# Spreading small reads, read-backs and weight loads over the input iterations of a hybrid encoder block on eight cores

## The chip, the cores and the metric

The kernel runs as one program on the 8 cores of one Trainium2 chip. Each core takes one half of one of the four sequences and recomputes what it needs of the other half; no core talks to another. The metric is the time on the device in microseconds of the slowest core. Lower is better.

## What is computed

An encoder block on x (4, 4096, 1024) in float32, with 16 meta tokens put in front (cut to what matters here):

```python
z = rms_norm(h, norm_mix_g)                       # (B, 4112, 1024)
p = z @ w_in                                      # value 512 | gate 512 | ssm_u 512
conv_out = silu(layer_norm(depthwise_conv31(v * sigmoid(gate))))
ssm_out = s5_mixer(ssm_u, ...)                    # 32 groups x 64 complex states, both directions
h = h + concat(conv_out, ssm_out) @ w_out
h = h + square(relu(rms_norm(h, norm_ffn_g) @ w_ff1)) @ w_ff2
out = rms_norm(h, norm_final_g)[:, 16:]
```

## The kernel before, in words

There is no scheduler: each engine's program is written out by hand as a Python function (`tensor_program`, `scalar_program`, `vector_program`, `gpsimd_program`, `sync_program`), and the engines meet in semaphores (`sig` counts up, `at` gives the value to wait for). Each engine works strictly in its written order, SyncE's DMA queue too: SyncE waits for the semaphores of a transfer before it issues it, and all that stands behind it waits as well.

The change lies in the input phase. It handles NT = 33 tiles of 128 positions: tile 0 holds the 32 special positions (meta tokens and their mirror), tiles 1 to 16 the far half in four blocks of four, tiles 17 to 32 the own half. Iteration n does for one tile:

- SyncE: `load(n+4)` into one of four buffers `xt` after z of tile n has been computed (line 1544), and `u_write(n-6)`, the u chunk `ust` to DRAM (line 1555). At n = 10, 14, 18, ... it also reads a whole block of u back in another layout (`u_read`, line 1559; two transfers of 256 KB, one for each 16 partitions). At n = 4, 7, 10, 13 it loads a quarter of the value and gate weights (`wstv_load`, 1 MB, line 1611). At n = 4 it bounces u of the special tokens through DRAM (`special_bounce`): one write, a wait for its landing, eight reads of 4 KB into `usp`.
- ScalarE (ACT): square of tile n+2 with its row sums (`s_sqt` or `s_zt` from `s_xt`, line 666), z of tile n+1 (`s_zt<-s_xt,s_ss`, line 673), the copy of transposed z to `zsl` (line 683), a u chunk (line 689), scaled weights `winu`, `winv`, copies `wb` (line 696).
- GpSimd (POOL): 1/rms of tile n+2 (`rstd`, two small instructions on `ss`, lines 1400 and 1395), which z waits for, and as many steps of the generator `weights()` as the table `W_AT` says. Its first eight steps scale the B matrices (`bt`, `bbar`, `bbf`) and turn a sign of `cmat`; then follow 16 batches of three steps (two products `ct`, one sum `cw`). The rest of the steps runs after the loop.
- TensorE (PE): transposes of z (line 285), a u chunk of 8 matmuls (line 308), transposes of `wsr` (line 325), from n = 23 on the far half's state inputs (`v_far`, line 344, from `uf`).
- VectorE (DVE): the `zsl` copy of even tiles (line 1156), batches of `wsr` (six steps each, table `EARLY`), and later the far half's reduction.

After the input phase come gate and value of the convolution group, `v_own` (reads `uo`), the scans on POOL and DVE, the convolution, the S5 outputs, the output projection and the feed-forward loop, which takes half the time.

Of the kernel before, what the change touches and what calls it, by code (L numbers as in the profile page):

```python
# [17 lines left out]
class Counts:  # L18
# [32 lines left out]
def _emit(nc, known):  # L51
    root = ExitStack()
    K = Counts(nc, root, known)
    sig, at, so_far = K.sig, K.at, K.so_far
# [24 lines left out]
    ssp = {n: nc.dram_tensor("ssp_" + n, [128 * 128], BF16).ap().tensor for n in ("u", "c")}  # L79
# [41 lines left out]
    usp = sm("usp", [128, 32, 4], BF16)  # L121
# [42 lines left out]
    uf = sb("uf", [128, 32, 256], BF16, UF)  # L164
    uo = sb("uo", [128, 32, 260], BF16, UO)
# [92 lines left out]
    def advance(gen, steps):  # L258
        for _ in range(steps):
            next(gen, None)  # L260
# [1132 lines left out]
    def gpsimd_program(G):  # L1393
# [3 lines left out]
        def rstd(n):  # L1397
            nr, s4 = nr_of(n), ss[n % 4]
            G.wait_ge(*at("sq", n))
            G.tensor_scalar(s4[:nr, 2:3], s4[:nr, 0:1], 1e-5, None, op0=ALU.add).then_inc(*sig("rstd", (n, "ms")))  # L1400
            G.wait_ge(*at("rstd", (n, "ms")))
            tt(s4[:nr, 1:2], s4[:nr, 2:3], mhalf[:nr, 0:1], ALU.pow).then_inc(*sig("rstd", n))
# [76 lines left out]
        rstd(0)  # L1479
        rstd(1)  # L1480
        wt = weights()
        W_AT = [2, 2, 2, 2, 2, 2, 1, 2, 1, 2, 1, 2, 1, 2, 1, 2, 1, 2, 1, 2, 2, 2, 1, 2, 1, 0, 0, 2, 1, 2, 1]
        for n in range(NT - 2):
            advance(wt, W_AT[n])
            rstd(n + 2)
# [53 lines left out]
    def sync_program(S):  # L1539
# [14 lines left out]
            S.wait_ge(*at("u_ev", i))  # L1554
            S.dma_start(out=bass.AP(scr["uf" if kind == "far" else "uo"], 512 * b + c * 128 * 2048, [[2048, 128], [1, 512]]), in_=ust[c][:]).then_inc(*sig("uw%d" % c, i, 16))

        def read_back(name, b, dst, done):
            for s in (2 * b, 2 * b + 1):
                S.dma_start(out=dst[16 * s:16 * s + 16, :, :], in_=bass.AP(scr[name], 256 * s, [[2048, 16], [16 * 2048, 32], [1, 256]])).then_inc(*sig(done, b, 16))

        def u_read(kind, b):
            for c in range(4):
                S.wait_ge(*at("uw%d" % c, (0 if kind == "far" else 16) + 4 * b + c))
            if kind == "far":
                if b == 0:
                    S.wait_ge(*at("lam", "powers"))
                    S.wait_ge(*at("bbar", "bf16"))
                read_back("uf", b, uf[:], "uf_in")
            else:
                if b == 0:  # L1570
                    S.wait_ge(*at("wbT", 14))
                read_back("uo", b, uo[:, :, 2:258], "uo_in")

        def special_bounce(name):
            S.dma_start(out=bass.AP(ssp[name], 0, [[128, 128], [1, 128]]), in_=stsp[:].rearrange("p s c k -> p (s c k)")).then_inc(*sig("ssp_w", name, 16))
            usp4 = usp[:].rearrange("p (l c) k -> p l (c k)", c=4)
            S.wait_ge(*at("ssp_w", name))
            for s in range(8):
                S.dma_start(out=usp4[16 * s:16 * s + 16], in_=bass.AP(ssp[name], 16 * s, [[128, 16], [2048, 8], [1, 16]])).then_inc(*sig("usp_in", name, 16))

        def c_write(v):
            kind, b, c = VGC[v]
# [25 lines left out]
        def wstv_load(i):  # L1608
            if i >= 2:
                S.wait_ge(*at("winv", 2 * (i - 2) + 1))  # L1610
            S.dma_start(out=wstv[i % 2][:], in_=w_in_v[:, 2 * i:2 * i + 2, 0:1024]).then_inc(*sig("wstv_in%d" % (i % 2), i, 16))
# [7 lines left out]
        for n in range(NT):  # L1619
            if n + 4 < NT:  # L1620
                load(n + 4)
            if n in (4, 7, 10, 13):
                wstv_load((n - 4) // 3)
            if n == 4:
                S.wait_ge(*at("u_ev", "sp"))
                special_bounce("u")
            if n == 12:
                S.dma_start(out=lnv[:], in_=lnv_d).then_inc(*sig("lnv_in", None, 16))
                S.dma_start(out=blk[:], in_=blk_d).then_inc(*sig("blk_in", None, 16))
            if n >= 10 and (n - 10) % 4 == 0:  # L1630
                b = (n - 10) // 4
                u_read("far" if b < 4 else "own", b % 4)
            if n >= 6:
                u_write(n - 6)
        u_write(27)
# [7 lines left out]
        c_write(2)  # L1643
        S.wait_ge(*at("vgx", 3))
        S.wait_ge(*at("spec_u", 1))
        special_bounce("c")
        for v in range(4, 17):
            c_write(v)
            if VGC[v][1] == 3:
# [2 lines left out]
        for j in range(4):  # L1652
            for gi in range(2):
                S.dma_start(out=bass.AP(srs, (2 * j + gi) * 16 * 496, [[496, 16], [8 * 16 * 496, 4], [1, 496]]),
                            in_=rs[32 * j:32 * j + 16, gi::2, :]).then_inc(*sig("rs_out", None, 16))
# [29 lines left out]
    vector_program(nc.vector)  # L1685
    gpsimd_program(nc.gpsimd)
    sync_program(nc.sync)
    root.close()
    return K.seen
# [93 lines left out]
```

## Time and profile before

| | us |
|---|---|
| median of 3 runs | 874.73 (871.86 to 878.75) |
| profiled execution, its time | 875.58 |
| its span (core 2, the slowest) | 874.3 |
| spans of the eight cores | 861.6 to 874.3 |
| PE busy | 771.1 (88%) |
| DVE busy | 491.7 (56%) |
| POOL busy | 396.7 (45%) |
| ACT busy | 360.8 (41%) |

A profile shows one execution, with the instructions of every core on a common kind of time line that begins at the core's first instruction. The span reaches from there to the last instruction; the time of an execution is a little more. Busy shares are means over stages with different limits: in the feed-forward loop PE is nearly always busy, in the input phase (the first 172 to 176 us on core 2) no engine is.

### The profile page before, as it was taken

The page shows a single profiled execution, that of the slowest core. Times are in us where ns is not written, and L with a number is a line of the kernel's source. Part 1 is how long each engine was busy: PE and PEld are TensorE (multiplying, and loading weights), DVE is VectorE, ACT ScalarE, POOL GpSimd, SP SyncE. Part 2 cuts the span into 40 slices and gives each one's busy share as a digit, 9 for nine tenths or more (in the row PEclk, how much of TensorE's full clock was granted, in tenths as well). Part 3 has the DMA queues.
Part 4 walks back from the last instruction along what each step waited for, and adds up shares of the span by engine and source line. Part 5 has one row for each costly group of instructions (what it writes and reads, how often), then busy time and mean ns, then how long its engine had stood idle before and what let it go on. Part 6 is the DMA issues. An engine that isn't in the chain of part 4 may idle for free.

```text
span 874.3 us, 14888 instructions; the slowest of 8 cores (861.6 to 874.3 us)
## 1 busy us (share of the span) xinstructions
PE 771.1 (88%) x4712; PEld 384.9 (44%) x4712; DVE 491.7 (56%) x935; ACT 360.8 (41%) x589; POOL 396.7 (45%) x432
## 2 busy tenths in 40 slices
PE   0456577789889998999999999999999999999995
PEld 0323334336335575455444444444444444444442
DVE  5736685777889976566453433424344352433676
ACT  5958977734135448666512111121111112111553
POOL 3777894985889825000324233233333333232220
PEclk9979888999999998999999999999999999999998
DMA  8558875872329935992050603206033060230143
GB/s 250 150 163 204 217 170 121 154 103 54 90 71 105 137 79 173 257 254 69 5 94 0 97 1 51 47 1 97 0 39 60 1 97 1 29 68 1 73 169 145
DMA packets 62716, 85.15 MB, mean 97 GB/s; under 512 B 7824, under 2 KB 45840, under 8 KB 62640
## 3 DMA queue, kind: packets, MB, share of 16 engines
q1 hardware_dynamic: 46512, 60.93, 29.0%
q0 software_dynamic: 14544, 19.79, 14.6%
q10 hardware_dynamic: 1584, 3.48, 1.0%
q8 instruction: 40, 0.66, 0.3%
q14 instruction: 36, 0.29, 0.1%
HBM read 85.56 MB, written 18.40 MB: 119 GB/s over the span
## 4 chain that ended last, share of the span: by engine, by line
PE 66%; POOL 9%; ACT 8%; issue 7%; DMA 5%; DVE 3%; SPq 2%; ACTq 0%; POOLq 0%; DVEq 0%
PE p_pb L573 25%; PE p_pb L560 25%; PE p_pb L533 6%; DMA s_xt<-xl 3%; PE p_pb L308 2%; ACT s_zt L673 2%; POOL s_yv L1515 1%; PE p_pb L388 1%; PE p_pb L430 1%; POOL s_pst L1320 1%; PE p_pb L440 1%; PE p_pb L441 1%; PE p_pb L285 1%; POOL s_vo L1383 1%; PE p_pb L542 1%
## 5 line engine op out<-in xcount | busy, mean ns | idle before, releaser
L890 DVE TENSOR_TENSOR s_h<-s_h,p_pb 128x512 f32<-128x512 f32 x280 | 189.7, 686 | 247.8 <-PE p_pb L573 246.7
L1395 POOL TENSOR_TENSOR s_hid<-s_rl 128x512 bf16<-128x512 f32 x128 | 132.3, 1039 | 318.9 <-ACT s_rl L858 318.9
L560 PE MATMUL p_pb<-s_zf,s_w1c 128*128 128x512 bf16 x1024 | 226.4, 379 | 0.0
L573 PE MATMUL p_pb<-s_w2c,s_hid 128*128 128x512 bf16 x1024 | 226.2, 379 | 0.0
L858 ACT ACTIVATE s_rl<-p_pb 128x512 f32<-128x512 f32 x128 | 75.9, 596 | 317.2 <-PE p_pb L560 306.5
L573 PEld LDWEIGHTS p_pb<-s_w2c,s_hid 128*128 128x128 bf16 x1024 | 100.1, 98 | 121.0 <-issue 0.6
L560 PEld LDWEIGHTS p_pb<-s_zf,s_w1c 128*128 128x128 bf16 x1024 | 99.9, 98 | 120.2
L285 PE MATMUL p_pb<-s_ident,s_zt 128*128 128x128 bf16 (+1 forms) x264 | 24.6, 249 | 65.3 <-ACT s_zt L673 65.2
L308 PE MATMUL p_pb<-s_zsl,s_winu 128*128 128x512 bf16 x256 | 70.9, 429 | 1.2 <-DVE s_zsl L1156 1.2
L388 PE MATMUL p_pb<-s_zsl,s_winv 128*128 128x512 bf16 x256 | 56.5, 379 | 5.1 <-DVE s_usc L1098 4.5
L285 PEld LDWEIGHTS p_pb<-s_ident,s_zt 128*128 128x128 bf16 (+1 forms) x264 | 18.9, 112 | 75.0 <-issue 74.5
L388 PEld LDWEIGHTS p_pb<-s_zsl,s_winv 128*128 128x128 bf16 x256 | 24.5, 98 | 36.3 <-issue 8.0
L308 PEld LDWEIGHTS p_pb<-s_zsl,s_winu 128*128 128x128 bf16 x256 | 26.6, 109 | 31.4 <-issue 13.0
L1395 POOL TENSOR_TENSOR s_cw<-s_ct,s_ct 128x1088 bf16<-128x1088 f32 x16 | 39.9, 2494 | 0.6
L673 ACT ACTIVATE s_zt<-s_xt,s_ss 128x1024 bf16<-128x1024 f32 (+1 forms) x33 | 37.9, 1149 | 5.0 <-POOL s_ss L1395 5.0
L1395 POOL TENSOR_TENSOR s_ct<-s_pwre,s_cmat 128x1088 f32<-128x1088 f32 x16 | 34.3, 2145 | 4.6 <-ACT s_winu L753 2.5
L1395 POOL TENSOR_TENSOR s_ct<-s_pwim,s_cmat 128x1088 f32<-128x1088 f32 x16 | 34.3, 2145 | 0.0
L533 PE MATMUL p_pb<-s_wout,s_mixc 128*128 128x512 bf16 x128 | 33.0, 379 | 0.7 <-DMA s_mixc<-scr_yc 0.7
L890 DVE TENSOR_TENSOR s_zf<-p_pb,s_pv 128x1024 bf16<-128x1024 bf16 x16 | 19.6, 1224 | 24.7 <-PE p_pb L542 24.7
L533 PE MATMUL p_pb<-s_wout,s_mixs 128*128 128x512 bf16 x128 | 32.8, 379 | 0.0
L890 DVE TENSOR_TENSOR s_wsr<-p_pb,s_wt 128x512 bf16<-128x512 f32 x32 | 20.7, 682 | 11.9 <-PE p_pb L325 11.9
L708 ACT ACTIVATE s_sgt<-p_pb 128x512 f32<-128x512 f32 (+1 forms) x16 | 9.2, 577 | 43.8 <-PE p_pb L388 43.8
(203 smaller groups left out, 982.6 us busy)
## 6 DMA issues: line engine op xcount, KB each, us to landing
s_xt<-xl SPq DMA_DIRECT2D x32, 512.0 KB, 6.0
s_h<-xl SPq DMA_DIRECT2D x16, 512.0 KB, 14.0
s_w1c<-w_ff POOLq DMA_DIRECT2D x8, 1024.0 KB, 12.3
s_w2c<-w_ff POOLq DMA_DIRECT2D x8, 1024.0 KB, 11.9
out<-s_h SPq DMA_DIRECT2D x15, 512.0 KB, 2.6
s_wstv<-w_in SPq DMA_DIRECT2D x4, 1024.0 KB, 9.6
s_kf<-scr_rs SPq DMA_DIRECT2D x8, 384.0 KB, 17.4
s_wstu<-w_in SPq DMA_DIRECT2D x4, 512.0 KB, 11.6
```

The source lines that it names most:

```text
L285: i = T.transpose(pbv[:, k * 128:k * 128 + nr], ZT[n % 2][:nr, k * 128:(k + 1) * 128], ident[:nr, :nr])
L308: mm = T.matmul(pb[i % 2][:], winu[:, k, c * 128:(c + 1) * 128], zrhs(kind, b, k), start=(k == 0), stop=(k == 7))
L388: mm = T.matmul(pb[VGB[v][half]][:, cols], winv[:, k, (1 - half) * 512 + cc * 128:(1 - half) * 512 + (cc + 1) * 128], zrhs(kind, b, k), st ...
L430: mm = T.matmul(pb[i % 2][:, 256 * dg:256 * dg + 256], cdb[q % 3][:, g % 4, 8 * d:8 * d + 8, :], uc[:, g, d:d + 256], start=(d == 0), stop ...
L533: mm = T.matmul(pb[OPB[t % 3][half]][:, :], src[:, k % 4, t * 128:(t + 1) * 128], wout[:, k, half * 512:(half + 1) * 512], start=(k == 4), ...
L560: mm = T.matmul(pb[f][:, :], w1c[fc % 2][:, k, f * 128:(f + 1) * 128], zf[:, k, b * 512:(b + 1) * 512], start=(k == 0), stop=(k == 7))
L573: mm = T.matmul(pb[4 + n % 4][:, :], hid[step % 2][:, f, ti * 128:(ti + 1) * 128], w2c[fc % 2][:, f, half * 512:(half + 1) * 512], start=f ...
L673: A.activation(ZT[n % 2][:nr, :], XT[n % 4][:nr, :], AF.Identity, scale=ss[n % 4][:nr, 1:2]).then_inc(*sig("z", n))
L708: A.activation(sgt_of(v)[:, 0:n], pb[VGB[v][0]][:, 0:n], AF.Sigmoid).then_inc(*sig("sg", v))
L858: A.activation(rl[f % 2][:], pb[f][:, :], AF.Relu).then_inc(*sig("relu", (step, f)))
L890: return V.tensor_tensor(o, a, b, op=op)
L1395: return G.tensor_tensor(o, a, b, op=op)
```

## The change

Four things are moved, all in the input phase; no instruction that computes is added or taken away.

- `special_bounce` is cut into `special_write` (at n = 5 instead of 4) and `special_read`, one read at each of n = 13 to 20, with the wait for the write's landing at n = 13. For the second bounce ("c", after the phase) the order is as before.
- The weight loads `wstv` stand at n = 3, 5, 10, 13 instead of 4, 7, 10, 13.
- The read-backs of far blocks 0 to 2 stand at n = 11/12, 15/16, 19/20, one half at a time, instead of both at 10, 14, 18; block 3 stays whole at 22. The own blocks 0 and 1 stand at n = 28 and 30 instead of 26 and 30; blocks 2 and 3 are unchanged.
- POOL's `W_AT` begins 0, 1, 2, 2, ... instead of 2, 2, 2, ....

```diff
-        W_AT = [2, 2, 2, 2, 2, 2, 1, 2, 1, 2, 1, 2, 1, 2, 1, 2, 1, 2, 1, 2, 2, 2, 1, 2, 1, 0, 0, 2, 1, 2, 1]
+        W_AT = [0, 1, 2, 2, 2, 2, 2, 2, 2, 2, 2, 2, 1, 2, 1, 2, 1, 2, 1, 2, 2, 2, 1, 2, 1, 0, 0, 2, 1, 2, 1]
...
-        def special_bounce(name):
+        def special_write(name):
             S.dma_start(out=bass.AP(ssp[name], 0, [[128, 128], [1, 128]]), in_=stsp[:].rearrange("p s c k -> p (s c k)")).then_inc(*sig("ssp_w", name, 16))
-            usp4 = usp[:].rearrange("p (l c) k -> p l (c k)", c=4)
-            S.wait_ge(*at("ssp_w", name))
-            for s in range(8):
-                S.dma_start(out=usp4[16 * s:16 * s + 16], in_=bass.AP(ssp[name], 16 * s, [[128, 16], [2048, 8], [1, 16]])).then_inc(*sig("usp_in", name, 16))
+
+        def special_read(name, s):
+            S.dma_start(out=usp[:].rearrange("p (l c) k -> p l (c k)", c=4)[16 * s:16 * s + 16],
+                        in_=bass.AP(ssp[name], 16 * s, [[128, 16], [2048, 8], [1, 16]])).then_inc(*sig("usp_in", name, 16))
...
-            if n in (4, 7, 10, 13):
-                wstv_load((n - 4) // 3)
-            if n == 4:
+            if n in (3, 5, 10, 13):
+                wstv_load((3, 5, 10, 13).index(n))
+            if n == 5:
                 S.wait_ge(*at("u_ev", "sp"))
-                special_bounce("u")
+                special_write("u")
+            if n == 13:
+                S.wait_ge(*at("ssp_w", "u"))
+            if 13 <= n < 21:
+                special_read("u", n - 13)
...
-            if n >= 10 and (n - 10) % 4 == 0:
-                b = (n - 10) // 4
-                u_read("far" if b < 4 else "own", b % 4)
+            if n in (11, 12, 15, 16, 19, 20):
+                u_read("far", (n - 11) // 4, ((n - 11) % 4,))
+            if n == 22:
+                u_read("far", 3)
+            if n in (28, 30):
+                u_read("own", (n - 28) // 2)
```

SyncE's queue around the special tokens, before; `xt_107` to `xt_110` are the four input buffers, and the load into `xt_108` behind the reads is that of tile 9:

```order
L1550 DMA s_xt_107<-xl 128x1024
L1611 DMA s_wstv_119<-w_in 128x2x1024
L1575 DMA ssp_u<-s_stsp 128x128
L1579 DMA s_usp<-ssp_u 16x8x16 x8
L1550 DMA s_xt_108<-xl 128x1024
L1550 DMA s_xt_109<-xl 128x1024
L1555 DMA scr_uf<-s_ust_121 128x512
L1550 DMA s_xt_110<-xl 128x1024
L1611 DMA s_wstv_120<-w_in 128x2x1024
```

The same place after the change:

```order
L1612 DMA s_wstv_119<-w_in 128x2x1024
L1550 DMA s_xt_107<-xl 128x1024
L1550 DMA s_xt_108<-xl 128x1024
L1612 DMA s_wstv_120<-w_in 128x2x1024
L1576 DMA ssp_u<-s_stsp 128x128
L1550 DMA s_xt_109<-xl 128x1024
L1555 DMA scr_uf<-s_ust_121 128x512
L1550 DMA s_xt_110<-xl 128x1024
```

Between the loads of tiles 8 and 9 (`xt_107`, `xt_108`) nothing stands any more; the second weight load and the special tokens' write stand between tiles 9 and 10.

SyncE's queue at the first read-back, before; the load into `xt_110` is that of tile 15:

```order
L1550 DMA s_xt_109<-xl 128x1024
L1611 DMA s_wstv_119<-w_in 128x2x1024
L1559 DMA s_uf<-scr_uf 16x32x256 x2
L1555 DMA scr_uf<-s_ust_121 128x512
L1550 DMA s_xt_110<-xl 128x1024
L1555 DMA scr_uf<-s_ust_122 128x512
L1550 DMA s_xt_107<-xl 128x1024
```

After the change:

```order
L1550 DMA s_xt_109<-xl 128x1024
L1612 DMA s_wstv_119<-w_in 128x2x1024
L1555 DMA scr_uf<-s_ust_121 128x512
L1550 DMA s_xt_110<-xl 128x1024
L1559 DMA s_uf<-scr_uf 16x32x256
L1555 DMA scr_uf<-s_ust_122 128x512
L1550 DMA s_xt_107<-xl 128x1024
```

The first half of the read-back stands behind the load of tile 15 instead of ahead of it, and ahead of that of tile 16; the second half follows an iteration later.

POOL's order up to the rstd of tile 7 (`ss_58` and the product before it), before; `ct` and `cw` are the steps of a batch:

```order
L1429 TENSOR_SCALAR s_cmat<-s_cmat 128x32x16
L1400 TENSOR_SCALAR s_ss_56<-s_ss_56 128x1
L1395 TENSOR_TENSOR s_ss_56<-s_ss_56,s_mhalf 128x1
L1395 TENSOR_TENSOR s_ct_101<-s_pwre,s_cmat 128x1088
L1395 TENSOR_TENSOR s_ct_102<-s_pwim,s_cmat 128x1088
L1400 TENSOR_SCALAR s_ss_57<-s_ss_57 128x1
L1395 TENSOR_TENSOR s_ss_57<-s_ss_57,s_mhalf 128x1
L1395 TENSOR_TENSOR s_cw<-s_ct_101,s_ct_102 128x4x272
L1395 TENSOR_TENSOR s_ct_101<-s_pwre,s_cmat 128x1088
L1400 TENSOR_SCALAR s_ss_58<-s_ss_58 128x1
```

After the change:

```order
L1400 TENSOR_SCALAR s_ss_57<-s_ss_57 128x1
L1395 TENSOR_TENSOR s_ss_57<-s_ss_57,s_mhalf 128x1
L1429 TENSOR_SCALAR s_cmat<-s_cmat 128x32x16
L1395 TENSOR_TENSOR s_ct_101<-s_pwre,s_cmat 128x1088
L1400 TENSOR_SCALAR s_ss_58<-s_ss_58 128x1
```

Three steps (the second product, the sum and the next batch's first product) stood ahead of tile 7's rstd and follow it now; the sign change of `cmat` has moved from ahead of tile 5's rstd (`ss_56`) to behind tile 6's (`ss_57`).

## Rows read from the trace of the kernel before

**Rows 1.** Spans of three of the cores (span, mean granted TensorE clock).

```profile
core 1: 863.3 us, clock 0.978
core 2: 874.3 us, clock 0.969
core 7: 872.2 us, clock 0.975
```

**Rows 2.** Waits of ACT on core 2, 0 to 172: us, times, longest.

```profile
ACT s_sqt L666 <- DMA s_xt<-xl: 8.4, 2, 5.7
...
ACT s_zt L666 <- DMA s_xt<-xl: 0.5, 1, 0.5
```

**Rows 3.** The same view of core 1.

```profile
ACT s_sqt L666 <- DMA s_xt<-xl: 1.1, 2, 0.6
...
ACT s_zt L666 <- DMA s_xt<-xl: 0.2, 1, 0.2
```

**Rows 4.** Chain of waits of core 2, its DMA pieces: start, us, what.

```profile
36.11 4.64 DMA ssp_u<-s_stsp
...
45.60 6.68 DMA s_xt<-xl
...
75.42 11.58 DMA s_xt<-xl
...
155.02 8.80 DMA s_xt<-xl
```

**Rows 5.** Timeline of ACT, core 2: start, us, instruction, [idle before <- releaser].

```profile
36.79 1.14 ACT L673 ACTIVATE s_zt<-s_xt,s_ss 128x1024 bf16<-128x1024 f32 x1
...
52.48 1.06 ACT L666 ACTIVATE s_sqt<-s_xt 128x1024 bf16<-128x1024 f32 x1 [5.72 <-DMA s_xt<-xl]
...
171.94 1.15 ACT L673 ACTIVATE s_zt<-s_xt,s_ss 128x1024 bf16<-128x1024 f32 x1
```

**Rows 6.** Timeline of SyncE's queue, core 2.

```profile
40.81 4.70 SPq L1579 DMA_DIRECT2D s_usp<-ssp_u  x8
45.60 0.85 SPq L1550 DMA_DIRECT2D s_xt<-xl  x2
...
71.44 1.71 SPq L1559 DMA_DIRECT2D s_uf<-scr_uf  x2
```

**Rows 7.** Timeline of ACT, z of tile 32 on core 1, then core 7.

```profile
160.65 1.15 ACT L673 ACTIVATE s_zt<-s_xt,s_ss 128x1024 bf16<-128x1024 f32 x1
...
165.97 1.15 ACT L673 ACTIVATE s_zt<-s_xt,s_ss 128x1024 bf16<-128x1024 f32 x1
```

**Rows 8.** Line 1579, core 2: issue ns min/median/max, first to last; landing.

```profile
L1579 SPq DMA_DIRECT2D s_usp<-ssp_u x8: 341/430/1475, 40.8 to 45.1; - x8
...
DMA to landing us min/median/max: 1.7/1.9/3.1
```

**Rows 9.** Line 1559 (both kinds of read-back), core 2: issue to landing.

```profile
DMA to landing us min/median/max: 4.6/6.6/13.9
```

**Rows 10.** Timeline of ACT on core 1, three of its waits.

```profile
45.30 1.15 ACT L673 ACTIVATE s_zt<-s_xt,s_ss 128x1024 bf16<-128x1024 f32 x1 [1.03 <-POOL s_ss L1395]
...
76.52 1.06 ACT L666 ACTIVATE s_sqt<-s_xt 128x1024 bf16<-128x1024 f32 x1 [0.47 <-DMA s_xt<-xl]
...
93.35 1.06 ACT L666 ACTIVATE s_sqt<-s_xt 128x1024 bf16<-128x1024 f32 x1 [0.63 <-DMA s_xt<-xl]
```

**Rows 11.** Timeline of POOL on core 1.

```profile
27.41 1.56 POOL L1429 TENSOR_SCALAR s_cmat<-s_cmat 128x512 f32<-128x512 f32 x1
...
33.98 2.15 POOL L1395 TENSOR_TENSOR s_ct<-s_pwre,s_cmat 128x1088 f32<-128x1088 f32 x1 [2.54 <-ACT s_winu L753]
...
38.19 0.23 POOL L1400 TENSOR_SCALAR s_ss<-s_ss 128x1 f32<-128x1 f32 x1
...
39.46 2.49 POOL L1395 TENSOR_TENSOR s_cw<-s_ct,s_ct 128x1088 bf16<-128x1088 f32 x1
...
120.31 0.22 POOL L1400 TENSOR_SCALAR s_ss<-s_ss 128x1 f32<-128x1 f32 x1 [0.47 <-ACT s_zt L666]
```

More of the change, by code:

```diff
@@ L1555, in u_write, with read_back, u_read @@
             S.dma_start(out=bass.AP(scr["uf" if kind == "far" else "uo"], 512 * b + c * 128 * 2048, [[2048, 128], [1, 512]]), in_=ust[c][:]).then_inc(*sig("uw%d" % c, i, 16))
-        def read_back(name, b, dst, done):
-            for s in (2 * b, 2 * b + 1):
+        def read_back(name, b, halves, dst, done):
+            for s in [2 * b + k for k in halves]:
                 S.dma_start(out=dst[16 * s:16 * s + 16, :, :], in_=bass.AP(scr[name], 256 * s, [[2048, 16], [16 * 2048, 32], [1, 256]])).then_inc(*sig(done, b, 16))
-        def u_read(kind, b):
-            for c in range(4):
-                S.wait_ge(*at("uw%d" % c, (0 if kind == "far" else 16) + 4 * b + c))
+        def u_read(kind, b, halves=(0, 1)):
+            if 0 in halves:
+                for c in range(4):
+                    S.wait_ge(*at("uw%d" % c, (0 if kind == "far" else 16) + 4 * b + c))
             if kind == "far":
-                if b == 0:
+                if b == 0 and 0 in halves:
                     S.wait_ge(*at("lam", "powers"))
                     S.wait_ge(*at("bbar", "bf16"))
-                read_back("uf", b, uf[:], "uf_in")
+                read_back("uf", b, halves, uf[:], "uf_in")
             else:
@@ L1571, in u_read @@
                     S.wait_ge(*at("wbT", 14))
-                read_back("uo", b, uo[:, :, 2:258], "uo_in")
-        def special_bounce(name):
+                read_back("uo", b, halves, uo[:, :, 2:258], "uo_in")
+        def special_write(name):
             S.dma_start(out=bass.AP(ssp[name], 0, [[128, 128], [1, 128]]), in_=stsp[:].rearrange("p s c k -> p (s c k)")).then_inc(*sig("ssp_w", name, 16))
-            usp4 = usp[:].rearrange("p (l c) k -> p l (c k)", c=4)
-            S.wait_ge(*at("ssp_w", name))
-            for s in range(8):
-                S.dma_start(out=usp4[16 * s:16 * s + 16], in_=bass.AP(ssp[name], 16 * s, [[128, 16], [2048, 8], [1, 16]])).then_inc(*sig("usp_in", name, 16))
+        def special_read(name, s):
+            S.dma_start(out=usp[:].rearrange("p (l c) k -> p l (c k)", c=4)[16 * s:16 * s + 16],
+                        in_=bass.AP(ssp[name], 16 * s, [[128, 16], [2048, 8], [1, 16]])).then_inc(*sig("usp_in", name, 16))
         def c_write(v):
@@ L1645, in sync_program @@
         S.wait_ge(*at("spec_u", 1))
-        special_bounce("c")
+        special_write("c")
+        S.wait_ge(*at("ssp_w", "c"))
+        for s in range(8):
+            special_read("c", s)
         for v in range(4, 17):
```

## The prediction

> **What bounds the kernel now.** I read the spans of the cores first [rows 1]. The time is that of the slowest core; here core 2 (874.3 us), then core 7 (872.2), while core 1 takes 863.3. All run the same program at nearly the same granted clock, so I asked where they part. The windows and the timeline of ScalarE (ACT) say: in the input phase. The last z activation of that phase (tile 32) starts at 171.94 on core 2 [rows 5], at 165.97 on core 7 and at 160.65 on core 1 [rows 7]. From there to the end it is 702.4, 706.2 and 702.6 us. The rest of the kernel is a nearly constant tail, and a microsecond won before tile 32 on the slowest core is a microsecond of the result, until another core is slowest.
>
> What parts the cores is in the waits of ACT [rows 2, 3]. Core 2 waits 8.4 us in two places for an input tile, core 1 only 1.1 us. The chain of waits of core 2 [rows 4] gives the reason. The special tokens' write takes 4.64 us to land, SyncE stands in its queue until then, issues eight small reads (4.70 us, [rows 6]), and only then, at 45.60, issues the load of tile 9. That load was free to go when z of tile 5 ended, at 36.79+1.15 = 37.94 [rows 5]: 7.7 us late. It lands 6.68 us later, and ACT's square of tile 9 starts at 52.48 after 5.72 us idle [rows 5]. The second wait is for tile 15: its load is issued at 75.42, behind the read-backs of 71.44 [rows 6], and takes 11.58 us [rows 4]. The third piece is tile 31, 8.80 us, behind the own half's first read-back. What waits behind ACT is everything: z feeds the transposes, these the u matmuls and both halves of the zsl copies.
>
> **The change part by part.** The base is core 1, which already runs nearly without the big wait, so it shows in rows what follows on which engine when tile 9 is on time.
>
> *Special tokens.* The write stays (now at n=5); the wait on its landing and the eight reads leave the place between tile 8 and tile 9. On core 2 the load of tile 9 then goes at about 38.0 and, by its own 6.68, lands at about 44.7; by the 11.58 of the slowest load in [rows 4] at 49.6. ACT asks for it at 52.48-5.72 = 46.8, so the low case costs nothing and the high one 2.8. I take nothing, since the high row is a load behind 1 MB of weights and 0.5 MB of reads, and here neither is ahead of it. The eight reads cost SyncE 0.43 us each wherever they stand [rows 8]. Spread, each stands behind the load of its iteration; the next load waits for a z in any case, which comes 3 to 6 us later. The waits ahead of the read at n=13 are long met. Cost 0; if that cover were gone 8 x 0.43 = 3.4 us.
>
> *wstv, four loads of 1 MB.* n=4 and 7 become 3 and 5. The second now stands behind tile 9 and ahead of tile 10. From tile 9's issue to tile 10's landing the queue carries 2 MB. Tile 15's load bounds it, 11.58 us behind 1 MB and more [rows 4]; tile 10, issued at about 41.1 and asked for at about 48.7 (core 1's 45.30 less 1.03, then about 4.4 us of ACT's order), has 7.6. Low 0, high 11.58-7.6 = 4.0. I take 0, because tile 10's queue has no read-backs in short rows in it, which is what separates the 6.68 load from the 11.58 one. This is the least certain zero.
>
> *Read-backs.* Both halves of a far read leave n=10, 14, 18 for single halves at n=11/12, 15/16, 19/20. So tile 15's load is issued before any of the bytes it waited for, instead of behind two reads; two such reads take 6.6 us in the median to land [rows 9]. The wait (0.47 on core 1 [rows 10], 8.4-5.7 = 2.7 on core 2 [rows 2]) goes, and the one at tile 19 (0.63 on core 1 [rows 10]) likewise. A half read now stands ahead of tiles 16, 17, 20 and 21; it is one of the two, so about 3 us in a load's path, against landings that come 3 to 4 us before they are needed. Own block 0 moves from n=26 to 28, behind the last load, so tile 31's 8.80 becomes one of the ordinary landings: core 1 has 0.2 us of wait there, core 2 0.5 [rows 2, 3]. Nobody needs those reads before v_own, which waits for the block 3 read after the phase; that one does not move.
>
> *POOL.* The first steps of its table (2, 2, 2, 2, 2, 2, 1...) become 0, 1, 2, 2...; both sum to 21 over n=0 to 11 and are equal afterwards. Tile 2's rstd is no longer behind the first products, but tile 4's data bounds the stretch up to z of tile 3, so 0. Tile 7's is no longer behind a product, a sum and the next product: ACT's 1.03 us wait on core 1 [rows 10] goes. What is put off must be caught up. On core 1 POOL runs from 33.98 to its wait before 120.31 with almost no idle time [rows 11]. Now it starts the first cw product after tile 6's rstd and after the sign change of cmat. ACT's square of tile 6 begins where POOL is released today, at 33.98, and takes 1.1 us as at 76.52 [rows 10], the rstd about 0.8 (38.19 to 39.46 without the half microsecond that POOL idles in it), the sign change 1.56: 37.4, which is 3.4 later, less the 39.46-38.19 = 1.3 us of rstd and idle time that no longer lie inside. So each rstd from tile 11 on comes 2.1 us later than on core 1 now. Laid beside ACT's order, this leaves z of tile 12 0.5 us, z of tile 17 about 0.6 and z of tile 22 about 0.5 short of the gain they would have; DVE's wsr batches, which follow z of 18, keep theirs.
>
> *Sum on core 1.* 1.03+0.47+0.63+0.18 = 2.3 us of ACT's waits, less about 0.9 lost to POOL (the mean of the three shortfalls is 0.5, and PE's transposes that wait on DVE hide none of it at the end): 1.4 gained, tile 32 at about 159.3. If POOL takes all of it, 0; if none, 2.3.
>
> *Sum on the slow cores.* Their rest beyond core 1 was the late tile 9 and what hung on it, so all arrive at about 159.3: core 2 at 159.3+702.4 = 861.7, core 7 at 159.3+706.2 = 865.5. Core 7 becomes the slowest. The profiled run took 875.58 with a span of 874.3, 1.3 more: 866.8. It lies 0.85 above the median of the runs (874.73), so against that median the forecast is 865.9, rounded **866 us**, 1.0% less.
>
> *A rule against it.* The eight reads are issued from 40.8 to 45.1 and land 1.9 us after their issue in the median, 3.1 at most [rows 8]: they overlap, and the last is in by 48.2. By these rows a single one costs a tile load near it nothing that ACT sees, and the sum has 0 for it. The Trainium skill (DMA: Bandwidth & Descriptors, Specifications) says that pieces under 512 B do not run at line rate, since the engine reads and modifies them; here they are 32 B, and after the change they stand among the tile loads. A strong form of that would put a landing of 1.9 us each into the queue and change the sum by 15 us; it is the third rival.
>
> **The rivals.** *Weights ahead of tile 10 (or POOL) take part of it.* POOL taking the whole gain of core 1, or the 4.0 us above in full: tile 32 at 160.7 to 163.3, so 867.4 to 870. For it: the slow cores are those on which transfers land late in general (core 2's write 4.64). Against: core 1 passes with 1.1 us of waits in all. Chance 0.24.
>
> *Nothing changes.* The slow cores are slow because of others' traffic, and tile 9 then lands late from 38.0 as it did from 45.60. For it: only some cores have it. Against: the load's issue is 7.7 us late by the program's order, whatever the traffic. The result would be within 872 to 877. Chance 0.07.
>
> *Slower: the small reads hold up the tiles behind them.* A queue drained in order lets each of the eight add its 1.9 us landing to the tile load issued next, at n=14 to 21, with a half read's 3 more on four of them. 8x1.9+4x3 = 27 us, less some 3 us of slack once (not each time, since a stream of loads that is the bound stays it): 24, against 9 gained on the slowest core. 866+24 = about 890. It turns the result to slower once all of it passes 9 us, 1.1 us per read. For it: tile 9, right behind the burst, took 6.68 us. Against: the eight took 48.2-40.8 = 7.4 us together, half of what they would have one after the other. Chance 0.07.
>
> The forecast itself, all cores at about 159 and the slowest tail deciding, has 0.62; its own range is 862 (all tails like core 2's, 861.7+1.3-0.85) to 868.
>
> **How the numbers follow.** The range 861.5 to 872.5 holds the forecast and the first rival and leaves out half of each of the others and some spread. About 1% is what a measurement of this kernel can tell from no change; that line is 866.0, right on the forecast. So the main case splits: faster by over 1% 0.48, within 1% 0.44 (the other half, the first rival, most of the second), slower 0.08.
>
> **What would show it.** The load of tile 9 issued near 38 on every core, and ACT's waits for input tiles under 1.5 us on each; z of tile 32 within 157.5 to 161.5 on all eight; ACT's waits for POOL's rstd at tiles 12, 17 and 22 in place of the one at tile 7; the tail unchanged at 700 to 706. The prediction is wrong in its zero on weights if ACT waits at tile 10, in its zero on reads if it waits at 14 to 21, and in its tail if the cores, now in step, take over 706 us after tile 32.

## The result, and the profile after

| | before | after |
|---|---|---|
| median, us | 875.06 (22 runs) | 872.41 (22 runs) |
| ratio, 95% interval | | 0.9965 (0.9954 to 0.9977) |
| profiled execution, time / span of its slowest core | 875.58 / 874.3 | 870.04 / 868.9 |
| tile 32's z, mean of eight cores | 165.5 | 161.7 |
| from there to the end, mean | 702.4 | 703.8 |
| load of tile 9 issued, mean | 44.4 | 38.3 |
| ACT's waits for an input tile, from 26 us to tile 32, mean | 4.7 | 1.0 |

Faster by 0.35%: within 1%, and 6.4 us above the forecast. 872.41 lies just inside the range, whose upper end is 872.5; the likeliest case did not happen.

The time of a run is that of one core of eight, and which one changes from run to run. A finer measure serves below: the mean span of all eight cores over all compared runs of a kernel, with its standard error. (Ratios, mean spans and intervals leave out runs in which the cores of one half of the chip were granted a lower clock and took longer; medians hold all.) It is 868.2 +- 0.1 before and 865.9 +- 0.1 after. The slowest core's span is 873.8 +- 0.2 and 870.3 +- 0.2 in the mean.

Spans by core, kernel after (view of the cores), for [rows 1]:

```profile
core 0: 868.9 us, clock 0.982
core 1: 863.4 us, clock 0.978
core 2: 867.6 us, clock 0.981
...
core 7: 862.9 us, clock 0.979
```

Where [rows 6] had eight reads ahead of tile 9's load, SyncE's queue on core 2 now reads:

```profile
38.76 0.33 SPq L1550 DMA_DIRECT2D s_xt<-xl  x1
39.14 0.43 SPq L1612 DMA_DIRECT2D s_wstv<-w_in  x1
39.66 0.42 SPq L1576 DMA_DIRECT2D ssp_u<-s_stsp  x1
```

The load goes 6.8 us earlier on this core (45.60 before), on all eight between 37.5 and 39.9. ACT's waits on core 2, the view of [rows 2]:

```profile
ACT s_zt L666 <- DMA s_xt<-xl: 5.7, 3, 2.9
...
ACT s_sqt L666 <- DMA s_xt<-xl: 0.7, 2, 0.4
```

The 8.4 us in two places have become 0.7. The first row is mostly from the start (two waits that end by 24.84), but 1.63 us of it stand at the last tile. ACT's timeline, core 2:

```profile
157.64 1.06 ACT L666 ACTIVATE s_zt<-s_xt 128x1024 bf16<-128x1024 f32 x1 [1.63 <-DMA s_xt<-xl]
...
161.90 1.15 ACT L673 ACTIVATE s_zt<-s_xt,s_ss 128x1024 bf16<-128x1024 f32 x1
```

Two things were not forecast. Core 1, the base of my sum, gains nothing (z of tile 32 at 160.65 before [rows 7], 160.55 after). And the tail is no constant: on core 0 it takes 708.0 us.

**Core 1: the gain and where it goes.** ACT's timeline after (z of tile 9, z of tile 12, a copy `wb`, z of tile 13):

```profile
53.84 1.14 ACT L673 ACTIVATE s_zt<-s_xt,s_ss 128x1024 bf16<-128x1024 f32 x1
...
68.38 1.15 ACT L673 ACTIVATE s_zt<-s_xt,s_ss 128x1024 bf16<-128x1024 f32 x1 [0.52 <-POOL s_ss L1395]
...
74.33 1.01 ACT L696 COPY s_wb<-p_pb 128x1024 bf16<-128x1024 bf16 x1 [2.38 <-PE p_pb L325]
...
76.29 1.14 ACT L673 ACTIVATE s_zt<-s_xt,s_ss 128x1024 bf16<-128x1024 f32 x1
```

and before (z of tile 9, the copy, z of tile 13):

```profile
55.15 1.14 ACT L673 ACTIVATE s_zt<-s_xt,s_ss 128x1024 bf16<-128x1024 f32 x1
...
72.96 1.01 ACT L696 COPY s_wb<-p_pb 128x1024 bf16<-128x1024 bf16 x1 [0.84 <-PE p_pb L325]
...
74.92 1.14 ACT L673 ACTIVATE s_zt<-s_xt,s_ss 128x1024 bf16<-128x1024 f32 x1
```

Tile 9's z (first rows) comes 1.3 us earlier, tile 12's (68.38) waits 0.52 us for POOL as I had forecast, and at tile 13 (last rows) the core is 1.4 us behind. The loss is not ACT's half microsecond but what it does to PE. PE's timeline after:

```profile
69.78 0.61 PE L285 MATMUL p_pb<-s_ident,s_zt 128*128 128x128 bf16 x8 [2.35 <-ACT s_zt L673]
70.22 3.39 PE L308 MATMUL p_pb<-s_zsl,s_winu 128*128 128x512 bf16 x8
```

and before:

```profile
69.94 0.61 PE L285 MATMUL p_pb<-s_ident,s_zt 128*128 128x128 bf16 x8 [1.73 <-ACT s_zt L673]
70.39 1.89 PE L308 MATMUL p_pb<-s_zsl,s_winu 128*128 128x512 bf16 x8
```

After 2.35 us of idle time in place of 1.73 the u chunk takes 3.39 us in place of 1.89. The windows view (columns: stretch, length, busy time and count of PE, PEld, DVE, ACT, POOL, then granted clock, DMA share, GB/s) gives the granted clock of that stretch as 0.59, so for most of it the engine is at 1.2 GHz; in the stretch 69.9 to 73.0 before it is 1.00:

```profile
69.80:73.60 3.80, 3.80 (x18) 1.76 (x19) 3.61 (x7) 2.15 (x4) 3.51 (x4) 0.59 1.10 201
```

**Core 0: the tail.** PE's timeline at the start of the output projection, after:

```profile
350.65 0.38 PE L533 MATMUL p_pb<-s_wout,s_mixc 128*128 128x512 bf16 x1 [1.40 <-DMA s_mixc<-scr_yc]
353.98 0.59 PE L533 MATMUL p_pb<-s_wout,s_mixc 128*128 128x512 bf16 x1 [2.95 <-DMA s_mixc<-scr_yc]
354.35 1.91 PE L533 MATMUL p_pb<-s_wout,s_mixs 128*128 128x512 bf16 x4
356.06 1.91 PE L533 MATMUL p_pb<-s_wout,s_mixc 128*128 128x512 bf16 x4
...
365.57 0.61 PE L542 MATMUL p_pb<-s_ident,s_zt 128*128 128x128 bf16 x8
```

and before:

```profile
355.43 0.38 PE L533 MATMUL p_pb<-s_wout,s_mixc 128*128 128x512 bf16 x1 [0.72 <-DMA s_mixc<-scr_yc]
355.64 1.02 PE L533 MATMUL p_pb<-s_wout,s_mixs 128*128 128x512 bf16 x4
...
364.27 0.61 PE L542 MATMUL p_pb<-s_ident,s_zt 128*128 128x128 bf16 x8
```

PE waits 4.4 us in place of 0.7 for read-backs of `mixc`, and behind the wait four matmuls take 1.91 us in place of 1.02. Nearly all of the spread between tails lies between this point and the hidden layer; from the hidden layer's first matmul to the end of the span it is 452.2 us on cores 0 and 1, before and after.

**Which cores are slow.** The trace's timestamps show that the eight executions of one run don't begin together. In each of the 16 profiles of this case exactly four begin within 0.5 us of each other, one of each of the pairs (0, 1), (2, 3), (4, 5), (6, 7); the others begin 32 us to 32 ms later. Below, "the four" are these, and "the others" or "the later cores" the rest. Means over the cores:

| profile | z of tile 32: the four / others | tail: the four / others |
|---|---|---|
| before | 167.4 / 163.6 | 702.3 / 702.4 |
| before, again (e12) | 168.5 / 162.9 | 702.4 / 701.5 |
| after | 162.4 / 161.1 | 705.3 / 702.4 |

Core 1, on which I built the sum, began 941 us after the first, when the four were done. Over all 16 profiles a tile load (tile 6 on) takes 6.0 us to land on the four and 5.4 on the others. That isn't a matter of running at the same time alone: 15 of the 64 other executions began 32 to 650 us after the four and went through their whole input phase while these ran, and their loads take 5.4 us too. What sets the four apart is that they begin in step; why that matters no run shows. Nor is a later core always a fast one. Core 2, the slowest of the profile before, began 85 us after the four and is in the 163.6 of the others; the three others without it have 160.8.

The clearer mark of a slow core in the old queue is the late load itself. In the four profiles that have it (before, e5, e12, e13) the load of tile 9 is issued at 41.6 to 42.4 on 12 cores, and their tile 32 comes at 159.6 to 165.8; on the other 20 it is issued at 44.1 to 47.3, and tile 32 comes at 164.5 to 171.9.

The Trainium skill (HBM Reference, Specifications) says that the two cores of a pair share one memory's bandwidth. The four that begin together here are of four different pairs and still have the longer landings; in e2 (below) no pair mate begins before 1161 us, when the four are done, and the four take 6.2 us against 5.1. So what they share can't be that alone.

### The profile page after: what moved, and what is told of

The parts are those of the page before. It is cut to its first block, busy times and chain, and to the rows that moved or that the text cites. A ratio compares the mean times of both kernels' runs of the same rounds, so it can differ in the third digit from the quotient of the medians.

```text
span 868.9 us, 14888 instructions; the slowest of 8 cores (862.9 to 868.9 us)
## 1 busy us (share of the span) xinstructions
PE 763.7 (88%) x4712; PEld 380.5 (44%) x4712; DVE 491.0 (57%) x935; ACT 360.7 (42%) x589; POOL 396.0 (46%) x432
## 4 chain that ended last, share of the span: by engine, by line
PE 69%; POOL 14%; issue 6%; ACT 4%; SPq 3%; DMA 2%; DVE 1%; POOLq 0%; ACTq 0%; DVEq 0%
PE p_pb L573 25%; PE p_pb L560 25%; PE p_pb L533 7%; POOL s_ct L1395 4%; SPq L1603 2%; POOL s_cw L1395 2%; PE p_pb L308 2%; PE p_pb L479 2%; DMA s_xt<-xl 2%; ACT s_zt L673 1%; PE p_pb L388 1%; PE p_pb L430 1%; POOL s_pst L1320 1%; PE p_pb L440 1%; PE p_pb L441 1%
## 5 line engine op out<-in xcount | busy, mean ns | idle before, releaser
L285 PE MATMUL p_pb<-s_ident,s_zt 128*128 128x128 bf16 (+1 forms) x264 | 22.3, 234 | 61.8 <-ACT s_zt L673 61.7
L308 PE MATMUL p_pb<-s_zsl,s_winu 128*128 128x512 bf16 x256 | 65.3, 403 | 0.6 <-DVE s_zsl L1156 0.6
L285 PEld LDWEIGHTS p_pb<-s_ident,s_zt 128*128 128x128 bf16 (+1 forms) x264 | 17.1, 105 | 70.9 <-issue 70.6
L533 PE MATMUL p_pb<-s_wout,s_mixs 128*128 128x512 bf16 x128 | 34.6, 395 | 0.0
L851 ACT ACTIVATE s_zt<-s_h,s_ss 128x1024 bf16<-128x1024 f32 x16 | 18.4, 1149 | 20.2 <-DVE s_ss L1270 20.2
```

What stands on the lines that cost most here:

```text
L285: i = T.transpose(pbv[:, k * 128:k * 128 + nr], ZT[n % 2][:nr, k * 128:(k + 1) * 128], ident[:nr, :nr])
L308: mm = T.matmul(pb[i % 2][:], winu[:, k, c * 128:(c + 1) * 128], zrhs(kind, b, k), start=(k == 0), stop=(k == 7))
L533: mm = T.matmul(pb[OPB[t % 3][half]][:, :], src[:, k % 4, t * 128:(t + 1) * 128], wout[:, k, half * 512:(half + 1) * 512], start=(k == 4), ...
L851: A.activation(zt2[t % 2][:], h[:, HS[t], :], AF.Identity, scale=s4[:, 2:3]).then_inc(*sig("z2", t))
```

## The experiments

None of these leaves work out. "e2" and so on are the first letters of the labels. Mean span is the measure defined above.

### The change taken apart

**e1_special_only**: the special tokens' edits alone (POOL's table, weights and read-backs as before).

```diff
+            if n == 5:
+                S.wait_ge(*at("u_ev", "sp"))
+                special_write("u")
+            if n == 13:
+                S.wait_ge(*at("ssp_w", "u"))
+            if 13 <= n < 21:
+                special_read("u", n - 13)
```

> The kernel before with the special tokens' part of the change alone: write at n=5, one small read at each of n=13 to 20; weight loads, read-backs and POOL's table as before. Theory (the gain came from tile 9's load, and POOL and TensorE's clock gave a part back): the load of tile 9 issued near 38 on every core, tile 32's z at 161 to 163 in the mean of the cores, time 872 to 873.5, so nearly all of the change's gain. Rival (the rest of the change carries it): tile 32's z stays above 164 in the mean and the time above 874.

Measured: ratio 0.9968 (0.9946 to 0.9989), mean span 867.1 +- 0.3. ACT waits 3.4 us for tiles (4.7 before); z of tile 9 comes 3.3 us earlier in the mean, tile 32's only 1.8.

**e14_old_read_backs**: e1 and the weights at 3, 5, 10, 13.

> The changed kernel with POOL's table and the read-backs of before (both halves at 10, 14 and 18, own blocks at 26 and 30), so that against e1_special_only it differs only in the first two weight loads, and against e2_dma_only only in the read-backs. Theory (the read-backs' move is what took ACT's waits for tiles from the 3.4 us of e1 to the 1.1 of e2; the weights' move is worth nothing): waits of 3 to 4 us, most of it at tiles 15, 19 and 31; ratio 0.996 to 0.998. Rival (the weights at 5 ahead of tile 10 in place of 7 ahead of tile 12 did it): waits near 1 us, ratio 0.993 to 0.995.

Measured: 0.9972 (0.9956 to 0.9989), mean span 867.0 +- 0.3. The weights' move is worth 0.1 +- 0.4 us, nothing that can be told from zero. The theory on the read-backs holds: ACT waits 3.8 us for tiles, and on core 6 most of it at tile 15, the place of [rows 4]:

```profile
82.58 1.06 ACT L666 ACTIVATE s_sqt<-s_xt 128x1024 bf16<-128x1024 f32 x1 [5.32 <-DMA s_xt<-xl]
```

**e2_dma_only**: the changed kernel with POOL's table of before.

```diff
-        W_AT = [0, 1, 2, 2, 2, 2, 2, 2, 2, 2, 2, 2, 1, 2, ...
+        W_AT = [2, 2, 2, 2, 2, 2, 1, 2, 1, 2, 1, 2, 1, 2, ...
```

> The changed kernel with POOL's table W_AT as before: only the queue's order changes. Theory (POOL's catching up takes back about 1 us between tiles 11 and 13): z of tile 13 on the cores without input waits near 75 instead of 76.3, ACT's 1.0 us wait for POOL at tile 7 back, tile 32's z within 1 us of the changed kernel, time 871.5 to 873. Rival (the later start of POOL's steps is worth something): time above 874.

Measured: 0.9937 (0.9910 to 0.9964), mean span 864.5 +- 0.2: 1.5 us less than the changed kernel. The four later cores have no wait for tiles and tile 32 at 158.3 to 159.8, what I had forecast for all eight. Of the four that begin together, two wait 3.6 and 3.3 us for tiles, core 0 longest at tile 16 (ACT's timeline):

```profile
84.51 1.06 ACT L666 ACTIVATE s_sqt<-s_xt 128x1024 bf16<-128x1024 f32 x1 [1.99 <-DMA s_xt<-xl]
```

Tile 16's load is issued at 71.0, with one half read issued 3.8 us ahead of it and the other 1.4 us behind it, and takes 13.3 us.

**e5_pool_only**: before with the new table alone.

> Before with the changed kernel's table of POOL steps and nothing else. Theory (POOL's debt costs what it gives): ACT's waits for POOL in the input phase rise from 2.0 us (mean over the cores, before) to 2.5 to 3.5, z of tile 13 on cores that have tile 9 in time does not come earlier, and the time is 874 to 877, ratio 0.999 to 1.003. Rival (the table is what gives the gain at tile 9, on top of the loads): z of tile 9 comes 1 us earlier on all cores and stays so; ratio 0.996 to 0.998, tile 32 a microsecond earlier in the mean than before's 165.5.

Measured: 1.0005 (0.9986 to 1.0024), mean span 868.6 +- 0.1 against 868.2 +- 0.1. The expectation of more waits for POOL failed (0.7 us against 2.0; waits for tiles rose instead), that on the time held. Alone the table costs 0.4 +- 0.2; on top of the transfers it costs 1.5 +- 0.3 (after against e2) and 1.4 +- 0.3 (e6 against e8).

**e3_lazy_weights**: the changed kernel with POOL's debt put off to n = 25, a place whose entry is 0.

```diff
-        W_AT = [0, 1, 2, 2, 2, 2, 2, 2, 2, 2, 2, 2, 1, ..., 1, 0, 0, 2, ...
+        W_AT = [0, 1, 2, 2, 2, 2, 1, 2, 1, 2, 1, 2, 1, ..., 1, 3, 0, 2, ...
```

> The changed kernel with a table that starts late as the change does and does not catch up: 18 steps instead of 21 over n=0 to 11, the three missing ones at n=25, where POOL idles. Theory (POOL's lag costs the gain at tiles 12 and 13, through a slower TensorE clock too): ACT's waits for POOL before tile 14 under 0.3 us, z of tile 13 near 74, tile 32's z 159 to 160.5 on the best cores, time 870 to 871.5. Rival (VectorE and TensorE bound the stretch from tile 18 on, so nothing before it counts): z of tile 13 earlier, tile 32's z as in the changed kernel, 872 to 873.

Measured: 1.0000 (0.9979 to 1.0022), mean span 869.1 +- 0.3. Tile 18's z comes 2 us earlier than in the changed kernel (95.2 in the mean against 97.2), so the debt is what costs there. But the three steps are missed later: every core has a wait of 4.3 to 6.0 us near 140, ACT's timeline on core 2:

```profile
137.37 1.01 ACT L683 COPY s_zsl<-p_pb 128x1024 bf16<-128x1024 bf16 x1 [5.95 <-POOL s_cw L1395]
```

### The read-backs

**e7_reads_late**: e2 with the half reads of far blocks 0 to 2 moved to iteration 22.

```diff
-            if n in (11, 12, 15, 16, 19, 20):
-                u_read("far", (n - 11) // 4, ((n - 11) % 4,))
-            if n == 22:
-                u_read("far", 3)
+            if n == 22:
+                for b in range(4):
+                    u_read("far", b)
```

> The changed kernel with the POOL table of before, and the six half read-backs of far blocks 0 to 2 moved from iterations 11 to 20 to iteration 22, where that of block 3 stands. To be laid beside the same kernel with the reads in place (the run of the transfers alone: ratio 0.9937, ACT's waits for tiles 3.6 and 4.5 us on its two slowest cores, up to 2.0 at tile 16, none on four others; z of tile 18 at 97.05 in the mean). Theory (a half read ahead of tiles 16, 17, 20 and 21 is what costs, and only on the cores that run at the same time as others): ACT waits under 0.5 us for tiles 15 to 21 on every core, z of tile 18 at 95.3 to 96 on all eight; then 2 MB of reads at once at tile 22 delay tiles 27 and 28 by 2 to 4 us, so tile 32 ends where it did or later: ratio 0.993 to 0.997. Rival (those cores' loads are late from the others' traffic alone): waits at tiles 15 to 20 stay at 2 to 4 us on the same number of cores.

Measured: 1.0094 (1.0061 to 1.0127). Up to tile 18 the theory holds: its z stands at 95.4 to 96.5 on all eight, 95.9 in the mean against 97.05 in e2. Tile 16's load, which in e2 lands in 12.1 us in the mean of the four and 8.4 of the others, lands in 4.7 and 5.0 without the reads. So the reads next to it go with 7.4 us more on the four and 3.4 on the others, and only the four pay in waits. Over tiles 15 to 21 the four take 9.1 us against 6.8 with the reads and 5.2 like the others without. That isn't all of the distance: for tiles 6 to 14, which come before any read-back, it is 5.5 against 4.2 (e2) and 5.1 against 4.7 (e7). Then PE's far state inputs come for these reads, sooner than I had it, and it waits on them, not on the loads (PE's waits, core 0):

```profile
PE p_pb L344 <- DMA s_uf<-scr_uf: 12.5, 1, 12.5
```

**e9_even_reads**: e8 (below) with the half reads at 11, 13, 15, 17, 19, 21 and the own blocks at 29 and 31.

> The kernel of the run e8 (the changed transfers, POOL's table of before, h early) with the half read-backs at iterations 11, 13, 15, 17, 19 and 21 in place of 11, 12, 15, 16, 19 and 20, and the own blocks 0 and 1 at 29 and 31 in place of 28 and 30, so that no two loads in a row have a read between them and tile 32's load has none right behind it. Theory (a read next to a load delays it, and what is left of ACT's waits for tiles on the four cores that run at the same time, 1.9 to 3.9 us in e8, comes from that): these waits fall to under 1.5 us, z of tile 32 on those cores from 160.0 to 163.9 to 159 to 161.5, the other four stay at 158.5 to 160; time 867.5 to 869.5, ratio 0.989 to 0.992. Rival (their loads are late from each other's traffic, wherever the reads stand): waits and time as in e8, ratio 0.992 to 0.994.

Measured: 0.9935 (0.9912 to 0.9959) on six runs, mean span 864.1 +- 0.6, against 0.9928 and 863.4 of e8. One part of the theory is seen: tile 32's load, with no read right behind it, lands in 4.6 us in the mean (6.8 in e8 and 6.7 in the changed kernel), and nobody waits for it. But ACT's waits for tiles are 2.2 us in all, against 1.6, from the reads among tiles 15 to 21, and there is no gain: in the time the rival's case. (e9 to e12 ran on a second chip, on which the kernel before has 868.1 +- 0.3.)

### The tail

**e4_h_loads_later**: the changed kernel with the first two loads of `h` (512 KB each) behind all reads of `mixc`.

```diff
-        for t in range(2):
-            h_load(t)
         for c in (2, 3):
             ...
-        for t in range(2, 16):
+        for t in range(16):
             h_load(t)
```

> The changed kernel with the first two loads of h moved behind the read-backs of the convolution's last two quarters. Theory for the tail (the output projection waits for these read-backs, which share the DMA engines with 1 MB of h; this wait and the clock that falls in it spread the tail from 700 to 708 us): waits of the output projection for mixc under 1 us on every core, the tail 700 to 703, time 868 to 871. Rival (the tail spreads for another reason, and the read-backs are held by their own issue): waits and tail as before, 872 to 873.

Measured: 0.9963 (0.9946 to 0.9981), mean span 866.9 +- 0.3. The wait for `mixc` falls to at most 2.3 us, and the tails don't get shorter (700.0 to 710.0): the wait is now for `h`, DVE on core 4:

```profile
DVE s_h L890 <- DMA s_h<-xl: 6.2, 1, 6.2
```

**e6_h_early**: the same two loads ahead of the first read of `mixc` instead, where SyncE would wait for the write.

```diff
+        for t in range(2):
+            h_load(t)
-        for c in range(2):
+        for c in range(4):
             S.wait_ge(*at("ycw%d" % c, 0))
             back_read("yc", c, c + 1, 0, 8, mixc)
```

> The changed kernel; the two loads of h that stand between the second and third read of mixc go ahead of the first one, so all four reads follow with nothing of 512 KB between them. Theory (the output projection's wait for mixc comes from these 1 MB ahead of the reads, and hurts most on the four cores whose executions begin together, tails 703.0 to 708.0 there against 701.4 to 703.6 on the others): PE's wait for mixc between 340 and 372 us falls from 1.7 to 4.3 us to under 1.5 on every core, the tail after tile 32 to 701 to 703.5 on all, the time by 1 to 3 us against the changed kernel: ratio to before 0.992 to 0.996. Rival (the cores that run together slow each other's transfers whatever their order): waits move to other reads, tails stay at 703 to 708 on those four, ratio 0.9955 to 0.998.

Measured: 0.9947 (0.9924 to 0.9970), mean span 864.7 +- 0.2, 1.2 +- 0.3 less than the changed kernel. The later cores have tails of 700.1 to 701.2 (701.4 to 703.6 after), the four 702.0 to 707.9, with waits for `mixc` up to 4.3 us. So both are half right: the order costs 1.4 us (the four) to 1.8 (the others), and what is longer on the four stays.

**e13_before_h_early**: the same edit on the kernel before.

> The kernel before with the two h loads ahead of all four reads of mixc, and nothing else. Theory (the tail after tile 32 follows from when the last read of mixc lands, which these 1 MB delay whatever the input phase does): tails 700 to 702.5 on most cores, the mean 1 us under the 702.2 of the two profiles of before, ratio 0.997 to 0.9995. Rival (the early h only helped because the changed kernel had made the cores meet there): tails as before, ratio 0.9995 to 1.001.

Measured: 1.0010 (0.9992 to 1.0029), mean span 868.0 +- 0.3 (868.2 before); tails 702.05 in the mean against 702.2 of the two profiles of before. The rival's case in the time. The later cores do gain (700.3 to 701.1 against 702.4 and 701.5 in the mean); on the four the tail is 703.4, against 702.3 and 702.4.

**e10_merged_mixc**: e8 with the third and fourth read of `mixc` as one, 8 issues of 128 KB behind both writes; TensorE and POOL wait for the one landing (not shown).

```diff
+        S.wait_ge(*at("ycw2", 0))
+        S.wait_ge(*at("ycw3", 0))
+        back_read("yc", 2, 4, 0, 8, mixc)
```

> The kernel of e8 with the third and fourth read of mixc made as one, eight issues of 128 KB in place of sixteen of 64 KB, after both writes. Theory (what is left of the output projection's wait, up to 2.9 us in e8 and 4.3 in e6 on the cores that run together, is SyncE's issuing of 16 reads at 0.45 to 0.48 us each behind the last write): the last read is issued 3 us earlier, the wait is under 1.5 us everywhere, tails 700 to 703 on all eight; ratio 0.991 to 0.993, against 0.9928 of e8. Rival (the reads are bound by their transfer, not their issue, and now the third starts later too): wait and tail the same or 1 us worse.

Measured: 0.9963 (0.9944 to 0.9982), mean span 865.7 +- 0.3, 2.4 us more than e8. My theory fell: PE waits on all eight cores, on core 5, one of the later ones, too:

```profile
PE p_pb L533 <- DMA s_mixc<-scr_yc: 2.5, 1, 2.5
```

In all kernels but the two with merged reads (112 executions of a core) the tail follows from when the last read of `mixc` lands, counted from tile 32's z:

| last read lands | under 188.5 | to 189.5 | to 190.5 | to 191.5 | to 192.5 | later |
|---|---|---|---|---|---|---|
| executions | 25 | 25 | 24 | 20 | 11 | 7 |
| mean tail | 700.8 | 701.8 | 702.4 | 704.5 | 705.4 | 707.6 |

It is 189.9 in the mean before and 191.0 after. A microsecond late costs 1.2 in the mean (a line through all 112). On core 0 above PE pays once in waiting and again in slower matmuls, which would make it more than 1; that it does so everywhere is not shown.

### Together, and the kernel before again

**e8_transfers_h_early**: e2 and e6 together.

> The changed kernel with the POOL table of before and with the two h loads ahead of all reads of mixc: both candidates for a gain together. Theory: tile 32 at 161.1 in the mean as in the run of the transfers alone, tail 701 to 703.5; time 869 to 871, ratio 0.990 to 0.993. Rival (tail set by cores running together): ratio 0.993 to 0.995 as without the h loads moved.

Measured: 0.9928 (0.9899 to 0.9956), mean span 863.4 +- 0.3: the best of all, 4.9 us under before in that measure and 2.6 under the changed kernel. **e11_even_and_merged** has e9's and e10's edits:

> Both edits of e9 and e10 on the kernel of e8. If both theories hold the time is 866.5 to 868.5, ratio 0.988 to 0.991; if neither does, 869 to 871, as e8.

Measured: 0.9939 (0.9920 to 0.9958), mean span 866.2 +- 0.3, no better than either in mean span.

**e12_before_again**:

> The kernel before, unchanged, for a second profile of it. Theory (a core is slow when its execution runs at the same time as three others): of the eight executions four begin within 1 us of each other and have tile 32 at 166 to 171, the others at 160 to 163; which cores these are may differ from the first profile. Rival (certain cores are slow): cores 0, 2, 3, 4 and 7 are the late ones again.

Measured, z of tile 32: 166.3 to 171.0 on the four that begin together (cores 1, 3, 4, 6), 159.6 to 165.7 on the others. Cores 1 and 6, fast in the first profile, are slow now: it goes by the execution, not the core. The theory's bound of 163 for the others failed on two, cores 0 and 2 (164.5, 165.7): as on core 2 before, a core outside the four can be late too.

## Why the prediction was wrong

By mean span, one edit after another:

| edit, on top of the row above | mean span | step |
|---|---|---|
| before | 868.2 +- 0.1 | |
| special tokens (e1) | 867.1 +- 0.3 | -1.1 |
| weights at 3, 5 (e14) | 867.0 +- 0.3 | -0.1 |
| read-backs (e2) | 864.5 +- 0.2 | -2.5 |
| POOL's table (after) | 865.9 +- 0.1 | +1.5 |

I had forecast 6.2 us in this measure (tile 32 from 165.5 to 159.3, the tail unchanged) and 8.8 on the slowest core of the profile; measured are 2.3, and 3.4 for the slowest core in the mean over runs. Step by step:

- *Tile 9's load goes near 38, and its late arrival goes.* Right: 38.3 in the mean, landing 4.7 us later at 43.0 (forecast 44.7); z of tile 9 is 4.7 us earlier.
- *wstv ahead of tile 10 costs nothing*, my least certain zero: right in the time, as e14 puts the whole edit at 0.1 +- 0.4. The sign that I had named against it does show: the four wait 0.3 to 1.1 us at tile 10 after, the others not at all, and in e14 nobody.
- *The small reads cost nothing.* Right, and with it the rival that would have made it slower falls: e1 and e14 have them at 13 to 20 and wait at the tiles behind old read-backs only. The Trainium skill's rule on pieces under 512 B (DMA: Bandwidth & Descriptors, Specifications) costs no tile load anything that ACT sees here.
- *The read-backs' waits at tiles 15, 19 and 31 go.* Right for 15 and 19, and larger than [rows 10] had it: 2.5 us in mean span, up to 5.3 at one tile (e14). *A half read ahead of a load costs nothing*: wrong for the cores that begin together (1.99 us at tile 16 in e2; with the reads away, tile 18 is 1.2 us earlier in the mean, e7). I took 3 us in the load's path, as half of 6.6, but [rows 9] gives 6.6 for each read by itself; with both halves next to it tile 16's load is 3.4 us longer on the later cores and 7.4 on the four (e7 against e2). For the slack of 3 to 4 us I had no row; on core 2 after, tiles 16 to 18 land 0.2 to 0.3 us before they are used. *Tile 31 becomes ordinary*: right for tile 31 (3.8 us to land on core 2), but the wait moved to tile 32, whose load has the own block's read right behind it and takes 8.3 us on core 2; I had only looked at loads behind a read. e9 moves that read and the load lands 2.1 us sooner in the mean.
- *POOL's later products cost core 1 0.9 of 2.3 us.* The mechanism was there and mis-sized. The 0.9 itself doesn't follow from the shortfalls named for it (0.5, 0.6 and 0.5). ACT's waits of half a microsecond at tile 12 came as forecast, but I let them count as half a microsecond. They lengthened PE's idle time to 2.35 us, its clock fell, and a chunk took 1.5 us more. With it core 1 got nothing at all; without the table the later cores have z of tile 18 at 95.3 to 95.8 (e2), with it at 96.2 to 96.9 (after), though tile 9 is 1.7 us earlier.
- *All cores arrive together at core 1's 159.3.* This is the step that failed first: they arrive at 160.6 to 164.0, 161.7 in the mean. I took one core, which ran when the four were done, as what the others would become. Its rows gave no ground for that: core 2 is 11.3 us behind core 1 at tile 32 [rows 5, 7], and its waits for tiles are only 7.6 us longer [rows 2, 3]. Tile 9's lateness went. What stayed is that loads take longer to land on the four, most of all where read-backs stand next to them (e7): 1.3 us at tile 32 after, 2.0 in e8.
- *The tail is a constant of 702 to 706.* Wrong: 1.5 us more in the mean, and the slowest core of the profile is now the one with the longest tail (core 0, tile 32 at 160.9, tail 708.0). It was the sign that I had named for a miss, over 706 us with the cores in step. It comes with later reads of `mixc`. Why these land 1.1 us later though that code is unchanged isn't settled. That the four now meet there is one reading. In the profiles where the four have tile 32 within 1.0 to 3.1 us of each other and the new transfers (after, e1, e4, e9) their tails are 704.7 to 706.5 in the mean; with 3.9 to 6.6 us between them (e2, e3, e6, e8, e14) they are 702.3 to 704.0. But in e5 they lie within 3.1 and have 702.3, so it is suggested, not shown; no run sets when the executions begin.

So the forecast's place (the waits of [rows 2]) was right, and four sizes were off: core 1 as template (1.3 us on four cores), the half reads, POOL's table (1.5 in mean span), the tail (1.5). These overlap and don't add up; in mean span the miss is 3.9 us, 2.4 of it by tile 32 and 1.5 in the tail. That the median lies inside the range, by 0.1 us, is luck. The first rival, with part of the gain given back by POOL, comes nearest to what happened; it named 867.4 to 870 and lacked the tail. What stands between two cores is no proof that the slower can become the faster.

## What to carry to other kernels

Before taking the fastest core as what the others will be, look in the trace at when each execution begins, and at whether the waits that you take away account for the whole distance between the two: here they gave 7.6 of 11.3 us. A fast core is no forecast for the others. Price a half microsecond's delay ahead of TensorE by what it does to the idle time before a long chunk: here the granted clock fell behind it, and the chunk took 1.5 us more. And keep POOL's early start as it was: the transfers alone, with the two `h` loads early, took 0.72% off where the whole change took 0.35%.

## What the runs showed of the hardware that I had not expected

- Of eight executions of one program four begin within 0.5 us, one of each core pair, the others later; the four land their tile loads in 6.0 us and the others in 5.4, also those that begin while the four still run.
- Reads next to the loads widen that distance: tiles 15 to 21 take 9.1 against 6.8 us with half reads among them (e2) and 5.2 on both without (e7).
- A read issued right behind a load delays it, not only one ahead: tile 32's load lands in 6.7 us (after) and 6.8 (e8) in the mean with 512 KB of reads issued 0.7 us behind it, and in 4.6 and 4.1 with these an iteration later (e9, e11).
- 16 reads of 64 KB serve PE better than 8 of 64 and 8 of 128 KB that wait for two writes: 2.4 us in mean span.
